# Masks ahead of banded scores, and all value tiles ahead of the first causal head's scores

## The diff under test

In the banded heads the identity-times-mask matmuls run first, with start=True, and wait only for the banks to be free; the scores then accumulate on top of them. In the first causal head the fourth value tile is moved ahead of the scores, and the scores wait for their own head's key; only the piece that goes to bank 4 waits until the keys there are read. ScalarE and VectorE follow the new order: the key's rotary low part ahead of the query, the value tile's high part ahead of a weight split, its low part ahead of the maxima.

```diff
-                def add(o, stationary, moving):
-                    return pe.matmul(o, stationary, moving, start=False, stop=True, skip_group_check=True)
+                def add(o, stationary, moving, start=False):
+                    return pe.matmul(o, stationary, moving, start=start, stop=True, skip_group_check=True)
...
-                def scores(pieces, banks, keys, queries):
+                def scores(pieces, banks, keys, queries, last_bank_free=None):
 
                     for n, (j, q0, w, b, col) in enumerate(pieces):
+                        if last_bank_free and n + 1 == len(pieces):
+                            pe.wait_ge(*last_bank_free)
...
                 def mla_scores(h):
                     s = h % 2
                     pe.wait_ge(*mq_l(h + 1))
-                    pe.wait_ge(*k_freed(h - s))
+                    if s:
+                        pe.wait_ge(*k_freed(h - s))
+                    else:
+                        pe.wait_ge(*mk_l(h // 2 + 1))
...
-                           lambda q0, w: (mq_hi[:, s, q0:q0 + w], mq_lo[:, s, q0:q0 + w]))
+                           lambda q0, w: (mq_hi[:, s, q0:q0 + w], mq_lo[:, s, q0:q0 + w]),
+                           None if h else k_freed(0))
...
                 def band_scores(t):
 
+                    both = cst[:, MASK_CAUSAL:MASK_PREV + 1, :].rearrange("p a c -> p (a c)")
+                    pe.wait_ge(*p_exp(banks_of(HEADS + 2 * t)))
+                    for r in range(2):
+                        add(band[r][0][:, :].rearrange("p (a c) -> p a c", a=2), cst[:, IDENT, :],
+                            both.unsqueeze(1).broadcast_to([P, 2, 2 * P]), start=True)
+                        add(band[r][1][:, 0:2 * P], cst[:, IDENT, :], both, start=True)
+                        add(band[r][1][:, 2 * P:3 * P], cst[:, IDENT, :], cst[:, MASK_CAUSAL, :])
                     pe.wait_ge(*rpo_l(t + 2))
-                    pe.wait_ge(*p_exp(banks_of(HEADS + 2 * t)))
...
-                                          (wq_lo if i == 1 else wq_hi)[rows, t, q0:q0 + w], start=col == 0 and i == 0,
-                                          stop=i == 2, skip_group_check=True)
+                                               (wq_lo if i == 1 else wq_hi)[rows, t, q0:q0 + w], start=False,
+                                               stop=i == 2, skip_group_check=True)
                         if n % 2:
-                            both = cst[:, MASK_CAUSAL:MASK_PREV + 1, :].rearrange("p a c -> p (a c)")
-                            for r in range(2):
-                                if b == 0:
-                                    mm = add(band[r][0][:, :].rearrange("p (a c) -> p a c", a=2), cst[:, IDENT, :],
-                                             both.unsqueeze(1).broadcast_to([P, 2, 2 * P]))
-                                else:
-                                    add(band[r][1][:, 0:2 * P], cst[:, IDENT, :], both)
-                                    mm = add(band[r][1][:, 2 * P:3 * P], cst[:, IDENT, :], cst[:, MASK_CAUSAL, :])
                             mm.then_inc(score_full.sem, 2)
... TensorE's order:
                     mla_q(0)
-                    for j in range(NB - 1):
+                    for j in range(NB):
                         mla_v(j)
                     mla_scores(0)
-                    mla_v(NB - 1)
                     mla_q(1)
... ScalarE's order:
+                    mla_v(NB - 1)
                     split(C["mla_v",] + 2)
-                    mla_v(NB - 1)
                     mla_q(1)
... VectorE's order:
                     latent_lo(2, ckn_lo[:, :], ckn_hi[:, :])
-                    split(7)
                     dve.wait_ge(*freed(("latent", 3)))
                     dve.tensor_tensor(ra[HEAD:P, :], rb[0:HEAD, :], rb[HEAD:P, :], ALU.add).then_inc(kr_sum.sem, 1)
-
-                    mla_q(0)
+                    split(7)
+
                     dve.wait_ge(*kr_hi(1))
                     dve.tensor_tensor(mk_lo[HEAD:P, 0, :], ra[HEAD:P, :], mk_hi[HEAD:P, 0, :].bitcast(F32),
                                       ALU.subtract).then_inc(kr_lo.sem, 1)
+                    mla_q(0)
                     mla_qk(0)
                     scaled(("gate", 0, 1), mix[:, 1, :])
                     split(C["mla_v",] + 2)
+                    mla_v(NB - 1)
                     mla_biggest(0)
-                    mla_v(NB - 1)
                     mla_q(1)
```

More of the change, by code:

```diff
@@ L783, in band_scores @@
                                 rows = slice(HEAD * r, HEAD * (r + 1))
-                                pe.matmul(band[r][b][:, col:col + w], (wk_lo if i == 2 else wk_hi)[rows, j * P:(j + 1) * P],
-                                          (wq_lo if i == 1 else wq_hi)[rows, t, q0:q0 + w], start=col == 0 and i == 0,
-                                          stop=i == 2, skip_group_check=True)
+                                mm = pe.matmul(band[r][b][:, col:col + w], (wk_lo if i == 2 else wk_hi)[rows, j * P:(j + 1) * P],
+                                               (wq_lo if i == 1 else wq_hi)[rows, t, q0:q0 + w], start=False,
+                                               stop=i == 2, skip_group_check=True)
                         if n % 2:
-                            both = cst[:, MASK_CAUSAL:MASK_PREV + 1, :].rearrange("p a c -> p (a c)")
-                            for r in range(2):
-                                if b == 0:
-                                    mm = add(band[r][0][:, :].rearrange("p (a c) -> p a c", a=2), cst[:, IDENT, :],
-                                             both.unsqueeze(1).broadcast_to([P, 2, 2 * P]))
-                                else:
-                                    add(band[r][1][:, 0:2 * P], cst[:, IDENT, :], both)
-                                    mm = add(band[r][1][:, 2 * P:3 * P], cst[:, IDENT, :], cst[:, MASK_CAUSAL, :])
                             mm.then_inc(score_full.sem, 2)
```

## What the kernel has to compute

```python
h = rms_norm(x, g_mix_pre)
proj = h @ w_in
(c_q, c_kv, k_rope, q_swa, k_swa, v_swa, q_sb, k_sb, v_sb, gate_logits) = jnp.split(proj, SPLIT_POINTS, axis=-1)
o_a = mla_branch(c_q, c_kv, k_rope, positions, g_q_lat, g_kv_lat, w_uq, w_ukv) @ w_o_mla   # 8 causal heads
o_b = swa_branch(q_swa, k_swa, v_swa, positions, swa_sinks) @ w_o_swa                      # 8 banded heads, window 128
o_c = stick_breaking_branch(q_sb, k_sb, v_sb) @ w_o_sb
...
# causal head:  s = where(key <= query, (q.k) * scale, -inf); softmax; @ v
# banded head:  s = where(0 <= query - key < 128, (q.k) * scale, -inf); softmax with a sink; @ v
```

## Where the time went without the edit

| | |
|---|---|
| profiled execution | 1743.34 us (span of the trace 1741.5 us) |
| TensorE busy | 1713.2 us, 98% of the span, granted clock 0.998 |
| VectorE / ScalarE / GpSimd busy | 62% / 49% / 8% |
| chain that ended last | TensorE 83%, issue 6%, VectorE 5%, ScalarE 3%, GpSimd 1% |
| a weight chunk split, first causal head | ScalarE 1.06 us at 54.17, then VectorE 1.22 us at 55.26 |
| maxima of the first causal head, VectorE | first at 56.40, last ends at 58.67 |
| fourth value tile's parts | ScalarE 0.60 us at 57.63, VectorE 0.68 us at 58.59 |
| all waits of TensorE that the trace lists by releaser | at most 6.3 us for any one |

### One profiled run, no edit

The page is one execution under the profiler, slowest core; times in us unless marked ns, Lnnn a source line. Parts: engine busy times, 40 slices in busy tenths (PEclk is TensorE's granted clock), DMA queues, the critical chain, the costliest instruction groups (busy, mean ns, idle before and its releaser), DMA issues.

```text
span 1741.5 us, 21885 instructions
## 1 busy us (share of the span) xinstructions
PE 1713.2 (98%) x8634; PEld 1445.0 (83%) x8634; DVE 1087.4 (62%) x1494; ACT 853.1 (49%) x1203; POOL 142.0 (8%) x140
## 2 busy tenths in 40 slices
PE   8999999999999999999999999999999999999997
PEld 6888888888898888888888888888888988888886
DVE  7886886675557534354587777867654665343545
ACT  7576566665445414121466755666544453232223
POOL 0111211111200000000001111111111000000000
PEclk9999999999999999999999999999999999999999
DMA  4221122222342222222321211122224222232222
GB/s 155 67 69 61 61 71 64 73 73 85 114 141 73 97 97 97 97 97 97 110 91 64 76 61 61 61 73 73 72 84 156 77 97 97 97 97 97 97 97 73
DMA packets 47638, 152.36 MB, mean 87 GB/s; under 512 B 5296, under 2 KB 9776, under 8 KB 47536
## 3 DMA queue, kind: packets, MB, share of 16 engines
q1 hardware_dynamic: 45520, 147.02, 25.4%
q10 hardware_dynamic: 2016, 3.94, 0.6%
HBM read 146.75 MB, written 4.19 MB: 87 GB/s over the span
## 4 chain that ended last, share of the span: by engine, by line
PE 83%; issue 6%; DVE 5%; ACT 3%; POOL 1%; DMA 1%; SPq 0%; ACTq 0%; DVEq 0%; POOLq 0%
PE bank L557 77%; PE bank L562 3%; PE bank L815 1%; PE bank L866 1%; ACT w_hi L1018 1%; POOL mix L2271 1%; DMA x<-in_x 1%; DVE w_lo L1561 0%; DVE hf L1608 0%; PE bank L566 0%; PE bank L665 0%; DVE x L1617 0%; DVE fb L1807 0%; ACT dn L1075 0%; DVE h_lo L1596 0%
## 5 line engine op out<-in xcount | busy, mean ns | idle before, releaser
L557 PE MATMUL bank<-h_hi,w_hi 128*128 128x512 f32 (+1 forms) x1224 | 477.1, 390 | 7.0 <-DVE h_lo L1596 5.1
L557 PE MATMUL bank<-h_lo,w_hi 128*128 128x512 f32 (+1 forms) x1224 | 471.7, 385 | 0.0
L557 PE MATMUL bank<-h_hi,w_lo 128*128 128x512 f32 (+1 forms) x1224 | 471.6, 385 | 0.0
L1018 ACT ACTIVATE w_hi<-raw 128x1024 fp32r<-128x1024 f32 (+2 forms) x269 | 271.1, 1013 | 219.9 <-DMA raw<-in_w 219.4
L1561 DVE TENSOR_TENSOR w_lo<-raw,w_hi 128x1024 fp32r<-128x1024 f32 (+2 forms) x269 | 316.8, 1181 | 63.9 <-ACT w_hi L1018 57.4
L557 PEld LDWEIGHTS bank<-h_hi,w_hi 128*128 128x128 f32 x1224 | 230.0, 188 | 57.6 <-DVE h_lo L1596 7.3
L557 PEld LDWEIGHTS bank<-h_hi,w_lo 128*128 128x128 f32 x1224 | 229.9, 188 | 46.9
L557 PEld LDWEIGHTS bank<-h_lo,w_hi 128*128 128x128 f32 x1224 | 230.1, 188 | 44.7 <-issue 1.4
L557 PE MATMUL bank<-u_hi,w_hi 128*128 128x512 f32 (+1 forms) x560 | 208.0, 371 | 0.0
L557 PE MATMUL bank<-u_hi,w_lo 128*128 128x512 f32 (+1 forms) x560 | 207.7, 371 | 0.0
L557 PE MATMUL bank<-u_lo,w_hi 128*128 128x512 f32 (+1 forms) x560 | 207.7, 371 | 0.0
(11 more groups left out here) (261 smaller groups left out, 2744.4 us busy)
## 6 DMA issues: line engine op xcount, KB each, us to landing
raw<-in_w SPq DMA_DIRECT2D x251, 512.0 KB, 3.3
x<-in_x SPq DMA_DIRECT2D x16, 256.0 KB, 3.7
side_raw<-in_w SPq DMA_DIRECT2D x6, 512.0 KB, 4.9
x_spill<-x ACTq DMA_DIRECT2D x8, 256.0 KB, 2.2
x<-x_spill SPq DMA_DIRECT2D x8, 256.0 KB, 3.1
out_y<-x SPq DMA_DIRECT2D x8, 256.0 KB, 2.1
raw<-in_w SPq DMA_DIRECT2D x8, 192.0 KB, 2.4
raw<-in_w SPq DMA_DIRECT2D x8, 128.0 KB, 2.3
```

What stands on the lines that cost most here:

```text
L557: mm = pe.matmul(o, s, m, start=start and i == 0 and j == 0, stop=last and i == n - 1 and j == 2, skip_group_check=True)
L1018: act.activation(chunk_in(gc, w_hi, side_hi)[:, 0:w], chunk_in(gc, raw, side_raw)[:, 0:w], ACT.Copy)\
```

## Forecast, written ahead of the run

The prediction took TensorE, busy 98% of the span, to bound the kernel. +3.0 us in the first causal heads and -2.4 us in the banded heads summed to +0.6 us: 1744.3 us, range 1740.6 to 1747.2.

## On the chip

Change in run time: +0.27%.

The changed kernel takes 1748.42 us (median of 8 runs, 1747.79 to 1748.75) beside 1743.57 us before: ratio 1.0027, 95% interval [1.0017, 1.0036], or 4.85 us slower. The profiled execution took 1748.16 us, its span is 1746.3 us (1741.5 before). TensorE is busy for almost the same time (1711.1 us for 1713.2); what grew is its waiting.

The account below looks back on a forecast made before the run.

Parts of the forecast that it names:

- a loss of 3.0 us in the first causal head: First causal head, two layers: the shift waits until 64.0 instead of 62.47, +1.5 us a layer, +3.0 in all.
- a gain of 2.4 us in the banded heads: Banded heads: masks in front leave one round trip less, 0.4 us in six calls, -2.4.
- forecast sum of +0.6: Whole kernel: +3.0 in the first causal heads and -2.4 in the banded heads, +0.6 us.
- TensorE's restart at the value tile near 55.45 us: First causal head: the fourth value tile waits for the second gate tile's bank; TensorE restarts about 1.05 us later.
- the shift 1.5 us late in each layer: Middle of the next gate tile: the shift waits for GpSimd's reduction, at 64.0 instead of 62.47, +1.5 us a layer.
- 0.4 us in six calls, -2.4: Banded heads: masks before scores save one round trip of about 0.4 us in six calls, -2.4 us.
- the layer's first call: Banded heads: each layer's first call gains nothing, since the rotation behind it waits for VectorE until 167.15 anyway.
- the later maxima: First causal head: VectorE's maxima come after a weight split and value low part, done near 62.0; reduction near 64.0.

## Looking back

### Why the prediction was wrong

The prediction forecast no measurable change, 1744.3 us (1740.6 to 1747.2), from a loss of 3.0 us in the first causal head and a gain of 2.4 us in the banded heads. The kernel became 4.85 us slower. Of the 4.25 us between the forecast sum of +0.6 and this, 2.4 are the gain in the banded heads, which did not come, and about 1.8 are the loss in the head, which was 4.8 us and not 3.0 (4.82 us is the delay with which TensorE reaches the rotation in the second layer's banded heads).

**The main cause of the slowdown, which the prediction had found.** The fourth value tile was moved ahead of the first head's scores, but it writes the bank of the second gate tile, and VectorE still emptied that bank only after the low parts of query and keys. TensorE stood idle for 2.1 us in each layer ahead of that tile, where it had waited 0.99 us for the keys, and the low clock often followed. The shift, which subtracts the maxima, then waited another 1.25 us in the first layer, since the maxima too came later. There, with the clock at full, idle times of 2.09 and 1.25 us stand in place of 0.99 and 0.49, which is 1.86 of the 2.12 us that the head lost. What shows the bank as the cause is one moved step: with the gate tile read out ahead of those low parts, in a pause of 0.70 us that VectorE had anyway, the otherwise unchanged new kernel took 1744.38 us, not told from the old one by its interval (ratio 1.0004 [0.9995, 1.0013]); 4.0 of the 4.85 us were gone. The head's change alone, with the old masks, took 1749.42 us.

**Where the 3.0 us fell short.** The prediction put TensorE's restart at the value tile near 55.45 us, 1.05 us late; it came at 55.42, so this step was right. The step that was sized too small is the next one, the shift 1.5 us late in each layer. From the head's query to its shift the two layers took 15.27 and 15.56 us instead of 13.15 and 13.12, so 2.1 and 2.4 us more. In the first layer the maxima ended at 62.37, not 62.0, the shift stood at 64.36, not 64.0, and the old shift's first matmul at 62.31, not at the 62.47 that was read from the chain of waits. In the second layer the idle time was followed by matmuls at half rate, which the prediction had not considered at all; as the shift then waited only 0.35 us, this made the head's delay no more than 0.3 us longer than in the first layer.

**The term that fell: the banded masks.** The step was "0.4 us in six calls, -2.4": masks in front of the scores spare TensorE a change between matmuls of 64 and of 128 rows, and the time saved was taken off the end. The 0.4 us were right as TensorE time: in the second call of the first layer masks and scores took 189.23 to 191.86 (192.90 less 1.04 of idle), 2.63 us, where they had taken 187.13 to 190.20, 3.07 us. But none of it was on the path. What follows each of those calls is a value tile that waits until VectorE has emptied the bank of the head before it, and that chain (sum of the denominators, logarithm, exponential, product) starts with the previous value tile and does not pass through the scores. From the last matmul of one value tile to the first of the next it took 3.78 us in both kernels (186.93 to 190.71 before, 189.12 to 192.90 after). The idle time of TensorE before the tile went from 0.51 to 1.04 us in that call, and from 0.23 to 0.74 and 0.75 in the next two. With the new masks alone the kernel took 1743.75 us (ratio 1.0000 [0.9992, 1.0009]), which leaves no room for a gain of 2.4 us. For the layer's first call the prediction had seen just this (the rotation waits for VectorE anyway) and had not asked it of the other three, though the old kernel's waits had the row: six waits for VectorE's product, 1.9 us in all.

**The order of the maxima.** The prediction counted the later maxima as the reason for the late shift. They make the wait that is seen before it (1.25 us), but with the old order put back and the bank's wait left the kernel still took 1747.35 us, 1.07 us less than the changed kernel and 3.75 us more than the old one: the wait went, most of the lateness stayed, in the profiled execution with half-rate matmuls behind the idle time in both layers. With the bank's wait gone and the new order kept, 1.24 us still stood before the shift, and yet the kernel was only 0.78 us above the old one, which may be noise. So with the bank free, what the relaxed key wait gains and what the longer way to the maxima takes about balance (13.27 us from query to shift, for 13.15 and 13.12); what each weighs alone is open, as no kernel with both put right was run.

### What to carry to other kernels

Before work is moved ahead, look up not only the wait that it is to avoid but every wait of the work that now stands first: here a bank that was emptied about 0.9 us after the old wait had ended. A stretch of the busiest engine is worth shortening only if no wait for another engine stands right behind it; if one does, even of 0.2 us, follow that engine's chain back, and if it does not pass through the stretch, count the saving as nothing.

### What the runs showed of the hardware

TensorE's clock can fall after an idle time of 2.1 us in a program that keeps it 98% busy. In five of the six places where that wait stood (two layers each of the changed kernel, of its head alone and of the one with the old order of maxima) the matmuls behind it ran at half rate, 0.43 us from start to start for 512 columns instead of 0.23, that is at 1.2 instead of 2.4 GHz; in the first layer of the changed kernel's profiled execution they did not. The half rate made value tile and scores 1.57 us longer in one first layer (4.53 for 2.96 us), part of which was given back where the shift then had less to wait (0.71 for 1.25 us). The old kernel's idle 0.99 us at the same place left the clock at full in both layers. The length of the idle time did not decide it alone: near the start of the program the old kernel's 2.71 us left the clock at full, while 1.78 us with the head's change alone, 2.35 us with the old order of maxima and 3.09 us with the gate tile moved were followed by the half rate. What decides is not shown. The Trainium skill, "Advanced Engine Details and Errata", section Clock Domains, says that the array's clock is gated to 1.2 GHz when it is idle; the level agrees with these rows.

With one change fewer from matmuls of 64 rows to such of 128 and back, masks and scores were 0.44 us shorter (2.63 for 3.07 us) with the same columns. That the change of rows costs this time is the likely reading; no run has it apart from the rest of the new order. The Trainium skill, "TensorEngine Tiling (Array Packing)", section Key Properties, says that a change of the tiling mode drains the engine; that fits these rows, which do not show the mechanism.
